# Spread weights in two buffers, v gathers and sums eight slots later, gate jobs ten slots behind their loads, normed and finished rows in one buffer

## The diff under test

- `spread` has two halves, used by grains in turn; ScalarE waits for the sums of the grain before the last instead of the last.
- `v` gathers begin at slot 13 after a grain's end (5 before), their sums at slot 16 (8 before). The end of a phase (`FIN_SLOT`) and the store of its rows follow, since they are counted from the sums.
- Jobs of kind `gate` come 10 slots, not 3, after those before them; the other jobs of the pass are placed a little denser for it.
- `h` (the rows to be finished) and `n2` (the normed rows) are one buffer. The load of `h` at slot 10 of a phase waits until ScalarE has copied the phase's `n2`; the load of the next `n2` waits until the earlier rows are finished.

```diff
--- before.py
+++ after.py
@@ -1176,15 +1176,15 @@
         gain2 = sb("gain2", [P, DM])
         gate2 = sb("gate2", [P, DM])
         final_g = sb("final_g", [P, DM])
-        h = sb("h", [P, DM])
         n2 = sb("n2", [P, DM])
+        h = n2
         tmp = sb("tmpF", [P, DM])
         qs = sb("qs", [P, QW])
         junk = sb("junkF", [P, DM], bf16)
         ring = sb("ring", [P, (RU + RV) * DM])
         u_rows = ring[:, 0:RU * DM].rearrange("p (r d) -> p r d", d=DM)
         v_rows = ring[:, RU * DM:].rearrange("p (r d) -> p r d", d=DM)
-        spread = sb("spread", [P, (GRAIN + 1) * QUAD])
+        spread = sb("spread", [P, 2, (GRAIN + 1) * QUAD])
         stat = sb("stat", [P, 2])
         iota_i = sb("iota_i", [P, TOPK], u32)
         iota16 = sb("iota16", [P, TOPK])
@@ -2044,7 +2044,7 @@
             @block.gpsimd
             def _(pool):
                 nc.gpsimd.iota(iota_i[:, :], pattern=[[1, TOPK]], base=0, channel_multiplier=0).then_inc(iota_done, 1)
-                nc.gpsimd.memset(spread[:, :], 0.0).then_inc(zero_done, 1)
+                nc.gpsimd.memset(spread[:, :, :], 0.0).then_inc(zero_done, 1)
 
             @block.scalar
             def _(act):
@@ -2078,7 +2078,7 @@
 
         GELU_AT, WEIGHT_AT, TURN_W_AT, SPREAD_AT = 0, 3, 4, 6
         TURN_I_AT, IDXT_AT = 14, 20
-        FETCH_AT, SUM_AT = 5, 8
+        FETCH_AT, SUM_AT = 13, 16
         FIN_SLOT = SUM_AT + GRAIN - QUADS + 2
         N2_SLOT, BACK_SLOT, OUT_SLOT = 104, 10, FIN_SLOT + 8
         ROUTE_PARTS = 2 * GRAIN_HEADS + GRAIN_HEADS + 1
@@ -2087,7 +2087,7 @@
         PE_COST = dict(mul=0.66, turn=0.5, turnq=0.4, score=0.45, att=0.58, sdec=1.5, soff=1.2, sy=0.7)
         FIRST_END, PASS_MARGIN = 30, 12
         LATE_SLOTS = 8
-        GAP = dict(gate=3, sdec=LATE_SLOTS + 3, att=11, y=4, ssd=4, mix=2, n2=8, q=1)
+        GAP = dict(gate=10, sdec=LATE_SLOTS + 3, att=11, y=4, ssd=4, mix=2, n2=8, q=1)
 
         part_slot, job_slot = {}, {}
         begin, start = FIRST2, 0
@@ -2183,6 +2183,8 @@
                     sp.wait_ge(s_n2[g % RT], 16 * tok_norms(g))
                     if t:
                         sp.wait_ge(n2_held, t)
+                    if t >= 2:
+                        sp.wait_ge(fin_done, t - 1)
                     sp.dma_start(n2[:, :], n2_scr[t * P:(t + 1) * P, :]).then_inc(s_n2in, 16)
 
                 load_n2(0)
@@ -2196,8 +2198,7 @@
                             sp_job(sp, job)
                         if i >= 1 and j == BACK_SLOT:
                             sp.wait_ge(s_keep[(i - 1) % MIX], 16 * ((i - 1) // MIX + 1))
-                            if i >= 2:
-                                sp.wait_ge(fin_done, i - 1)
+                            sp.wait_ge(n2_held, min(i + 1, TT))
                             sp.dma_start(h[:, :], h_scr[(i - 1) * P:i * P, :]).then_inc(s_back, 16)
                         if i >= 1 and j == OUT_SLOT:
                             sp.wait_ge(fin_done, i)
@@ -2252,13 +2253,13 @@
                         m = grain_ended(n, SPREAD_AT)
                         if m is not None:
                             act.wait_ge(turned_w, m + 1)
-                            if m:
-                                act.wait_ge(v_used, m * BATCHES)
+                            if m >= 2:
+                                act.wait_ge(v_used, (m - 1) * BATCHES)
                             else:
                                 act.wait_ge(zero_done, 1)
                             for r in range(TOGETHER):
                                 rows = slice(r * GRAIN, (r + 1) * GRAIN)
-                                dst = spread[rows, QUAD:].rearrange("p (s c) -> p s c", c=QUAD)[:, :, r:r + 1]
+                                dst = spread[rows, m % 2, QUAD:].rearrange("p (s c) -> p s c", c=QUAD)[:, :, r:r + 1]
                                 nc.scalar.activation(dst, ps_turn[rows, GRAIN:2 * GRAIN].unsqueeze(2), ACT.Copy).then_inc(spread_done, 1)
                         if j == FIN_SLOT + 3 and i >= 1:
                             act.wait_ge(fin_mean, i)
@@ -2440,7 +2441,7 @@
                         for q in range(QUADS):
                             nv = m * GRAIN + b * QUADS + q
                             c0 = QUAD + (q * BATCHES + b) * QUAD - b * TOGETHER
-                            last = nc.tensor.matmul(acc[q * QUAD:(q + 1) * QUAD, cols], spread[:, c0:c0 + QUAD], v_rows[:, nv % RV, cols],
+                            last = nc.tensor.matmul(acc[q * QUAD:(q + 1) * QUAD, cols], spread[:, m % 2, c0:c0 + QUAD], v_rows[:, nv % RV, cols],
                                                     start=(g == 0 and b == 0), stop=(g == GRAINS - 1 and b == BATCHES - 1))
                     last.then_inc(v_used, 1)
```

## The program it belongs to

```python
def peer(xn, w_q, sub_keys, u, v):
    ...
        q = (xc @ w_q).reshape(PEER_CHUNK, PEER_HEADS, 2, PEER_DHALF)
        s = jnp.einsum('thzd,znd->thzn', q, sub_keys).astype(jnp.float32)
        s1, i1 = lax.top_k(s[:, :, 0], PEER_TOPK)
        s2, i2 = lax.top_k(s[:, :, 1], PEER_TOPK)
        ...
        top, pos = lax.top_k(cand, PEER_TOPK)
        eidx = jnp.take_along_axis(cidx, pos, axis=-1)
        gate = jax.nn.softmax(top, axis=-1)
        act = jax.nn.gelu(jnp.einsum('thkd,td->thk', u[eidx], xc).astype(jnp.float32), approximate=False)
        return jnp.einsum('thk,thkd->td', (gate * act).astype(v.dtype), v[eidx])

def hybrid_layer(...):
    ...
    h = h + g1[:, None, :] * (mixed @ w_out)
    n2 = modulate(h, norm2_g, sh2, sc2)
    h = h + g2[:, None, :] * peer(n2, peer_wq, peer_keys, peer_u, peer_v)
    return h

def reference(...):
    ...
    return rms_norm(h, final_g)
```

## Where the time went without the edit

| | |
|---|---|
| time, median of 3 (lowest to highest) | 4566.15 us (4563.51 to 4571.95) |
| profiled execution: its own time / span | 4580.1 us / 4578.4 us |
| TensorE, VectorE, GpSimd, ScalarE busy | 63%, 58%, 45%, 17% of the span |
| DMA: read and written, mean rate | 1364.96 MB, 75.38 MB, 315 GB/s |
| queue of the gathers: bytes, share of 16 engines | 1086.75 MB, 63.2% |
| mean granted TensorE clock | 0.79 of full speed |

### Profiler output for the unedited kernel

The page is one execution under the profiler, slowest core; times in us unless marked ns, Lnnn a source line. Parts: engine busy times, 40 slices in busy tenths (PEclk is TensorE's granted clock), DMA queues, the critical chain, the costliest instruction groups (busy, mean ns, idle before and its releaser), DMA issues. The chain is left out here.

```text
span 4578.4 us, 38523 instructions
## 1 busy us (share of the span) xinstructions
PE 2871.3 (63%) x12379; PEld 1500.7 (33%) x12379; DVE 2632.8 (58%) x5465; ACT 777.4 (17%) x1601; POOL 2072.3 (45%) x2154
## 2 busy tenths in 40 slices
PE   4989996885755666794466757844667583333324
PEld 3867774542222432331133223322332230000000
DVE  3862218427467756446767565467775656666652
ACT  3323222311122210111122101112221010000000
POOL 1000303005455455454545555455555566666665
PEclk7989998997877888896777879976778795566556
DMA  7544634548989999998999999989999999999998
GB/s 198 119 127 139 171 99 153 163 166 328 376 318 332 340 377 406 377 374 306 357 340 332 401 406 406 371 321 348 357 335 401 406 408 378 395 357 374 376 354 312
DMA packets 566934, 1442.97 MB, mean 315 GB/s; under 512 B 85416, under 2 KB 184720, under 8 KB 565712
## 3 DMA queue, kind: packets, MB, share of 16 engines
q0 software_dynamic: 298768, 1086.75, 63.2%
q1 hardware_dynamic: 267968, 353.77, 22.4%
HBM read 1364.96 MB, written 75.38 MB: 315 GB/s over the span
## 5 line engine op out<-in xcount | busy, mean ns | idle before, releaser
L2397 DVE CUSTOM_DVE_ANT_0 junkF<-ring,ps_n2F 128x1024 bf16<-128x1024 f32 x1024 | 1249.1, 1220 | 884.6 <-DMA ring<-in_peer_u,idx 580.4
L2229 POOL DMA_INDIRECT ring<-in_peer_u,idx x1024 | 984.3, 961 | 1257.8 <-DVE dots L2397 752.4
L2443 PE MATMUL acc<-ring,spread 128*32 128x512 f32 x4096 | 713.2, 811 | 928.8 <-DMA ring<-in_peer_v,idxT 670.7
L2222 POOL DMA_INDIRECT ring<-in_peer_v,idxT x1024 | 981.3, 958 | 552.1 <-issue 309.6
L1680 PE MATMUL ps_l<-lane 128*128 128x512 f32 x1856 | 860.7, 617 | 121.4 <-DMA lane<-n_scr 67.3
L2443 PEld LDWEIGHTS acc<-ring,spread 128*32 128x32 f32 x4096 | 144.9, 134 | 1383.6 <-issue 1300.7
L1680 PEld LDWEIGHTS ps_l<-lane 128*128 128x128 f32 x1856 | 355.1, 197 | 593.5 <-issue 556.0
L1852 PE MATMUL ps_l<-lane 128*128 128x128 f32 x768 | 150.0, 357 | 159.6 <-ACT lane L1872 114.4
L1852 PEld LDWEIGHTS ps_l<-lane 128*128 128x128 f32 x768 | 133.0, 258 | 245.2 <-ACT lane L1872 162.7
L1843 PE MATMUL ps_l<-lane 128*128 128x512 f32 x192 | 131.4, 773 | 74.3 <-DVE lane L1945 71.6
L717 POOL MEMSET colmask<- 128x64 f32 x1 | 0.2, 156 | 363.3 <-POOLq L604 363.3
(11 more groups left out here) (327 smaller groups left out, 4046.1 us busy)
## 6 DMA issues: line engine op xcount, KB each, us to landing
lane<-in_w_in SPq DMA_DIRECT2D x18, 2048.0 KB
lane<-in_peer_wq SPq DMA_DIRECT2D x16, 2048.0 KB
adaB<-in_w_ada SPq DMA_DIRECT2D x16, 1024.0 KB
w_z<-in_w_in SPq DMA_DIRECT2D x16, 1024.0 KB
lane<-in_w_ssd_br SPq DMA_DIRECT2D x8, 2048.0 KB
lane<-in_w_na_br SPq DMA_DIRECT2D x8, 2048.0 KB
lane<-in_w_out SPq DMA_DIRECT2D x8, 2048.0 KB
ring<-in_peer_u,idx POOLq DMA_INDIRECT x1024
```

The source lines that it names most:

```text
L2222: pool.indirect_dma_start(v_rows[:, nv % RV, :], None, a["peer_v"][0], bass.IndirectOffsetOnAxis(ap=idxT[:, m % 2, col:col + 1], axis=0)). ...
L2229: pool.indirect_dma_start(u_rows[:, n % RU, :], None, a["peer_u"][0], bass.IndirectOffsetOnAxis(ap=idx[:, i % RI, j:j + 1], axis=0)).then_ ...
L2397: nc.vector.tensor_tensor_reduce(out=junk[:, :], in0=u_rows[:, n % RU, :], in1=ps_n[:, :], scale=1.0, scalar=0.0, op0=ALU.mult, op1=ALU.ad ...
L2443: last = nc.tensor.matmul(acc[q * QUAD:(q + 1) * QUAD, cols], spread[:, c0:c0 + QUAD], v_rows[:, nv % RV, cols], start=(g == 0 and b == 0) ...
```

## Timing with the edit

Slower: a run takes 1.0% more time than it did.

The change makes the kernel slower: 4615.23 us (median of 10, 4597.03 to 4626.56) against 4566.86 us (4558.0 to 4578.96), ratio 1.010 with a 95% interval of 1.0082 to 1.0118. That is 48 us more, above the predicted range and slower where faster was forecast. The profiled execution has a span of 4622.9 us and a granted clock of 0.787, so the clock (0.79 before) is not the reason.

The account below looks back on a forecast made before the run. From about 1200 us the gathers of u and v rows, with DMA engines hardly resting, were taken to set the pace. 4566 minus 35 minus 5 plus 10 gave about 4538 us; predicted 4540, 8 in 10 between 4490 and 4582.

Parts of the forecast that it names:

- The step that failed: Gate gap of ten slots: ScalarE's 117 us wait for gate weights may shrink, adding a gain of 5 us.
- strongest way to slower: SyncE's weight loads blocked behind the held row load, denser jobs starving TensorE: 4590 us with the drain; slower 0.23.
- The gain from the later sums: Eight more slots before v sums: 25 to 40 us of TensorE's 77 us spread-weight waits should reach the end.
- the second buffer: Second spread buffer frees ScalarE, which waited 218 us in ten waits before writing the only one.
- The drain: At the end: eight v gathers moved there from the start, about 1.3 us each, 10 us lost.
- The shared rows: One buffer for h and n2: its waits fall far from its use and cost nothing.
- The sum: Whole kernel: 4566 minus 35 minus 5 plus 10, given as about 4538 us.

## Review

### Why the prediction was wrong

**The main cause.** The gate gap of 10 alone makes the kernel before slower by 50 us (4626.0 against 4575.9 us, ratio 1.0101), as much as the whole change (48 us). It does so through SyncE, which issues its loads in order. The gap moves the opening of attention five slots later in each of three passes. There SyncE issues 18 loads one after another, which took 35 to 50 us with the gap alone. The loads of the score rows, from which VectorE picks the experts, are placed by fixed slots that did not move, and stand behind the burst before and after; only the room until their use shrank. VectorE then waited 12.0, 20.4 and 20.1 us behind the three openings, where it had waited 0, 6.6 and 0 us. At the second its dots stopped, the ring of five u rows stayed full, and GpSimd issued one gather in 20 us. With the gap of 10 kept and only the score loads put 12 slots earlier in SyncE's order, ahead of the openings, the kernel took 4565.6 us (ratio 0.9981), so all of the 50 us came back. The same earlier loads without the gap changed nothing (4574.6 us, 0.9995).

**The step that failed.** The prediction took the gap to matter only for ScalarE's wait for the gate weights (117 us) and priced it at a gain of 5 us; it measured 50 us of loss. A gap in this planner is not local: it moves the later jobs of the pass against the things that are placed by another count, here the score loads. The wait that was to shrink did not follow the gap: it was 78 us with the gap alone, 105 us with the whole change and 88 us with all of the change but the gap. The prediction's strongest way to slower did name denser jobs behind the gap, but with TensorE starved and the load of the rows to be finished blocking SyncE. SyncE was indeed the place. What blocked it were the attention loads, what starved was VectorE, and the shared row buffer, tried alone, cost nothing that can be told (4577.4 us, 1.0003).

**The gain from the later sums.** The prediction expected 25 to 40 us of TensorE's 77 us of waiting for spread weights to reach the end. With all of the change but the gap, the kernel took 4591.2 us, 1.0033 [1.0014, 1.0053] times the kernel before: slower, not faster. The wait itself is gone from the trace, as foreseen, but TensorE's wait for v rows took its place, 726 us where it had been 671. With the shared rows alone the same exchange came about by itself (17 and 726 us) and the time stayed. So, as far as these rows show, TensorE would have waited for the gathered rows in that time anyway. The prediction had the reason in its own text (the DMA share near 1, the v rows' wait of 671 us) and still let a third to a half of the wait through, with no row for that part. Nor did the second buffer free ScalarE, which had waited 218 us ahead of spreading: it still waited 200 us in the kernel with all of the change but the gap. So the buffer does not seem to have been what held it for the most part; it also waits there for the turned weights, and how much of the wait was theirs was not measured.

**The drain.** It was priced at 10 us for eight v gathers moved behind the last dot. The trace has 45 of them behind the last u gather, 37 before, and VectorE's wait for the last sum grew from 56.3 to 68.8 us, and from 54.8 us (shared rows alone) to 67.8 us (all but the gap): 12 to 13 us. Mechanism and size were right, and by its size it is most of the 15 us that remained without the gap.

**The shared rows.** They were said to cost nothing, and no cost can be told.

**The sum.** The terms as written, 4566 minus 35 minus 5 plus 10, make 4536 us, not 4538; nothing hangs on it.

**What stays open.** The parts do not add up: gap (50 us) and the rest (15 us) together make 65 us, and the whole change measured 48. Beside the gap of 10, putting gathers and sums of v back to their old slots did not help (4625.1 us, ratio 1.0105, against 4615.2 us, ratio 1.010, with overlapping intervals), so there the later sums may give back what the drain costs; this was not tested. Nor is it shown that the three waits behind the openings alone make up the 50 us. With the gap alone VectorE's wait for score rows rose by 80 us, 46 of them there; of the rest the longest, 18.4 and 18.9 us (15.6 and 11.7 before), stood behind loads from `n_scr`, and the earlier score loads removed these too. With the earlier loads and the old gap such waits went as well, 27 us of them away from the openings, without a gain. And since every score load was moved, what is shown is that the loss came through the score loads, not through which of them. Whether the gap of 10 is itself worth the 10 us by which the repaired kernel beats the one before (interval up to 0.9999) is not settled either, as the interval of the earlier loads beside the old gap (0.9978 to 1.0011) overlaps it.

### What to carry to other kernels

Where one planner spreads jobs by cost and other work is placed by fixed counts, a change of one gap shifts the two against each other, even where no order changes; list, for each engine that issues in order, how much room is left between a burst and the use of the load behind it, before pricing the gap itself. A load that the pace-setting engine needs belongs ahead of a burst of others in the issuing engine's order, even when its slot says that there is time. And a wait that vanishes under nearly full DMA engines is priced at nothing until a row shows that they rested during it.

### What the runs showed of the hardware

Issuing a load on SyncE was not a fixed cost. In the kernel before, the same kind of load (the attention bias, `rpm_scr`) took 0.49 us (the median of its 8 issues of 352 KB before the gathers began, at a DMA share of 0.80) and a median of 3.3 us with up to 9.0 us in the loop (24 issues of 256 or 352 KB), where the DMA share was 1.01 to 1.03 during the three bursts:

```profile
L1527 SPq DMA_DIRECT2D lane<-rpm_scr x24: 487/3329/9048, 1397.7 to 3359.8; - x24
L1527 SPq DMA_DIRECT2D ring<-rpm_scr x8: 486/486/1077, 787.9 to 857.1; - x8
```

(ns, shortest, median and longest, then first and last start us.) In the burst at the second opening the first loads went out in 0.4 to 1.8 us each and later ones took up to 9.0 us, so 18 loads held the engine for 43 us with no wait for a semaphore of the kernel in the trace. The Trainium skill, in "DMA: Bandwidth & Descriptors", section "Issuing engines are not separate DMA queues", states that loads issued from SyncE and from GpSimd run on the same 16 DMA engines; these rows agree with it so far as SyncE's issues slowed down beside GpSimd's gathers. The same section calls the time on the sequencer that starts a DMA "usually small relative to the DMA itself"; no row here sets these issues beside the landing of their loads, but their 43 us in a row were long enough to hold back a load that VectorE needed.
